# Scores in two 128-row passes over paired key parts, and compressed values padded to 128 rows

## The chip, the cores and the metric

One Trainium2 chip, eight cores. Each core computes 128 of the 1024 tokens of the output and runs the same program on its own window of the sequence. The time is that of the slowest core, in microseconds (us), as the device measures one execution.

## What is computed

One block of a model with 1024 tokens and width 1024: a norm, an input projection, two mixers side by side (sparse attention "NSA" with 8 query heads in 2 key groups, and a gated recurrence "HGRN2"), an output projection, and an MLP. The change is in the attention. For each head it needs scores against all keys of the sequence, against a window of the last 512, and against 63 compressed keys:

```python
s = jnp.einsum('bghqd,bgnd->bghqn', qb, kc).astype(jnp.float32) * scale      # compressed
p_cmp = masked_softmax(s, cmp_end[None, :] <= t[:, None])
o_cmp = jnp.einsum('bghqn,bgnd->bghqd', p_cmp.astype(dtype), vc)
...
s = jnp.einsum('bghqd,bgqkd->bghqk', qb, k_sel).astype(jnp.float32) * scale  # selected blocks
o_slc = jnp.einsum('bghqk,bgqkd->bghqd', p.astype(dtype), v_sel)
...
s = jnp.einsum('bghqd,bgkd->bghqk', qb, kwb).astype(jnp.float32) * scale     # window
o_win = jnp.einsum('bghqk,bgkd->bghqd', p.astype(dtype), vwb)
return (gb[..., 0:1] * o_cmp + gb[..., 1:2] * o_slc + gb[..., 2:3] * o_win).astype(dtype)
```

The head dimension is 64. All 16 blocks of 64 tokens are selected, so the second part is attention over all earlier tokens.

## The kernel before

Exact products are made from two parts: a value is split into a high part of type fp32r and a low part, the rest (`split_high` on ACT, `split_low` on DVE). `three_passes` (L1344) multiplies high by high, high by low and low by high, three matmuls into the same place of PSUM.

Keys are prepared in rows of tokens (`prep`: squares on ACT, norm and rotation on DVE), transposed on PE (`pre`), and copied out of PSUM: ACT writes the high part times a gain (L893), DVE the low part (L1161). `KT_H` and `KT_L` hold the two parts, the 64 dimensions of group 0 in partitions 0 to 63 and those of group 1 in 64 to 127; `QT_H` and `QT_L` hold the queries in the same way, and `kcT_H` and `kcT_L` the compressed keys. So a score matmul of one head contracts over 64 rows of the array.

There are 16 rounds, two for each head. An even round takes all 1024 tokens, an odd round the 640 tokens of the window and 64 compressed places. A round is: `scores` on PE (in an even round 3 passes for each of two spans of 512 columns; in an odd one 3 of 512, 3 of 128 and 3 of 64), `maximum` with the mask on DVE (L1121), exponential on ACT (L919), transposes of the probabilities on PE in two groups (L1488), copied back by ACT (first group) and DVE (second group, L1201), and `values` on PE (L1504), for the compressed part with 64 rows. Behind the values of every odd round DVE runs `finalize` (six small instructions, L1131 to L1145), ahead of the next round's maximum.

The order of all engines is written out by `schedule()` (L151). It lays the steps of attention between "fill" matmuls, the 19 projection units of 24 matmuls (`unit_step`, L1450); a round has 10 fills between scores and the first transposes, 6 to the second and 5 to the values. Weight splits, gates (DVE and ACT), and the steps of the recurrence (`tree`, `kT`, `state`) are put in between by due times. Each engine runs its part of that list strictly in order, with semaphores between them. Ahead of the rounds stand the preparations: `pre vc`, `pre kw`, `prep k1`, `pre kc`, `prep q`, `hidden`, `pre ks`, `compressed`, `pre q`. A `pre` on PE waits until the copies of the one before it are out of PSUM banks 4 and 5. `hidden` multiplies with compression weights whose loads on SP's queue each wait for an earlier split. From L1625 on the output projection and the MLP follow, with weights that are loaded into a ring of 14 places and split by ACT and DVE.

Of the kernel before, what the change touches and what calls it, by code (L numbers as in the profile page):

```python
# [13 lines left out]
P = 128  # L14
# [136 lines left out]
def schedule():  # L151
# [79 lines left out]
    fill(15)  # L231
    out.append(("pre", "kw"))
    out.append(("prep", "k1"))
# [11 lines left out]
    out.append(("compressed", 0))  # L245
    fill(11)
    out.append(("pre", "q"))
    fill(8)
# [73 lines left out]
def program(nc, xT, x_own, w_b, w_main, w_cmp, c_small, c_rope, c_masks, c_tree, out):  # L322
# [87 lines left out]
    kcT_H = sb("cmp_kT_high", [P, NCP], F32R, take(4 * NCP))  # L410
    kcT_L = sb("cmp_kT_low", [P, NCP], F32R, take(4 * NCP))
    vcx = sb("cmp_v", [NCP, NG, DK + 1], F32, take(8 * (DK + 1)))
# [24 lines left out]
    pool_set, table_loaded = sem("pool_set"), sem("table_loaded")  # L437
# [9 lines left out]
    pre_full, pre_act, pre_rest = sem("rows_transposed"), sem("rowsT_by_act"), sem("rest_of_rowsT_out")  # L447
    pe_out, lb_step, lb_exp = sem("pe_columns_out"), sem("lb_step"), sem("lb_exp")
# [156 lines left out]
    def pre_to(name, which):  # L605

        if name == "q":
            return (QT_H, QT_L)[which][:, :, :].rearrange("p i t -> p (i t)"), 0
        return (KT_H, KT_L)[which], NT * P if name == "kw" else 0

# [69 lines left out]
    with nc.Block() as block:  # L680
# [60 lines left out]
        @block.gpsimd  # L741
        def _(pool):
            pool.memset(eps[:], EPS).then_inc(pool_set, 1)
            pool.memset(ones[:], 1.0).then_inc(pool_set, 1)
            pool.memset(zero[:], 0.0).then_inc(pool_set, 1)
            pool.memset(V[:, :, :, DK:DK + 1], 1.0).then_inc(pool_set, 1)
            pool.memset(vcx[:, :, DK:DK + 1], 1.0).then_inc(pool_set, 1)

            pool.wait_ge(acc_step, KC - 1)
            pool.memset(hid[:, :, :, NCMP:NCP], 0.0).then_inc(pool_set, 1)  # L750
            for stage, i in SCHEDULE:
                if stage == "tree" and 1 <= i < len(LEVELS):
                    l = i - 1
                    if l:
                        pool.wait_ge(f_up, l)
                    else:
                        pool.wait_ge(f_ready, HH)
                        pool.wait_ge(pre_full, pre_count_full("ks", 2))
                    a, b = f_pairs(l)
                    dst = hF[l + 1][:, :]  # L760
                    dst = dst.rearrange("p (h n c) -> p h n c", h=HH, c=1) if l == 0 else dst.unsqueeze(2)
                    pool.tensor_tensor(dst, a, b, ALU.mult).then_inc(f_up, 1)
        @block.scalar
        def _(act):
# [87 lines left out]
            for stage, i in SCHEDULE:  # L852
# [27 lines left out]
                elif stage == "pre":  # L880
                    if i in ("vc", "kc"):
                        act.wait_ge(pre_full, pre_count_full(i, 1))
                        if i == "kc":
                            pair_tokens(lambda o, v, rows: act.activation(o, v, ACT.Copy, scale=gain_col("kc", rows)), pre_act, 1, 0)
                        else:
                            pair_tokens(lambda o, v, rows: copy(o, v), pre_act, 0, 0)
                            act.wait_ge(pre_full, pre_count_full(i, 2))
                            pair_tokens(lambda o, v, rows: copy(o, v), pre_rest, 0, 1)
                    else:
                        to, c0 = pre_to(i, 0)  # L890
                        for n, (bank, w, c) in enumerate(pre_banks(i)):
                            act.wait_ge(pre_full, pre_count_full(i, n + 1))
                            act.activation(to[:, c0 + c:c0 + c + w], ps[:, bank, 0:w], ACT.Copy, scale=gain_col(i)).then_inc(pre_act, 1)  # L893
# [6 lines left out]
                elif stage == "compressed":  # L900
                    act.wait_ge(cmp_full, 1)
                    act.wait_ge(pool_set, 5)
                    copy(vcx[:, :, 0:DK], ps[0:NCP, 6, P:2 * P].rearrange("p (g d) -> p g d", g=NG)).then_inc(cmp_act, 1)
                    act.wait_ge(cmp_full, 2)
                    for g in range(NG):
                        copy(kcT_H[g * DK:(g + 1) * DK, :], ps[g * DK:(g + 1) * DK, 7, g * NCP:(g + 1) * NCP]).then_inc(cmp_act, 1)
# [83 lines left out]
        def _(dve):  # L990
# [156 lines left out]
            for stage, i in SCHEDULE:  # L1147
# [4 lines left out]
                elif stage == "pre":  # L1152
                    if i == "kc":
                        dve.wait_ge(pre_full, pre_count_full(i, 2))
                        dve.wait_ge(ht_low, KC)
                        pair_tokens(lambda o, v, rows: dve.tensor_scalar(o, v, gain_col("kc", rows), None, ALU.mult), pre_rest, 1, 1)
                    elif i != "vc":
                        (to, c0), (hi, _) = pre_to(i, 1), pre_to(i, 0)
                        for n, (bank, w, c) in enumerate(pre_banks(i)):
                            dve.wait_ge(pre_act, pre_count(i, 0) + n + 1)  # L1160
                            dve.scalar_tensor_tensor(to[:, c0 + c:c0 + c + w], ps[:, bank, 0:w], gain_col(i),  # L1161
                                                     hi[:, c0 + c:c0 + c + w].bitcast(F32), ALU.mult, ALU.subtract).then_inc(pre_rest, 1)
# [8 lines left out]
                elif stage == "compressed":  # L1171
                    for g in range(NG):
                        dve.wait_ge(cmp_act, 2 + g)
                        dve.tensor_tensor(kcT_L[g * DK:(g + 1) * DK, :], ps[g * DK:(g + 1) * DK, 7, g * NCP:(g + 1) * NCP],
                                          kcT_H[g * DK:(g + 1) * DK, :].bitcast(F32), ALU.subtract).then_inc(cmp_dve, 1)
# [167 lines left out]
        def _(pe):  # L1343
# [114 lines left out]
            def scores(r):  # L1458
                h = r // 2
                g, i = divmod(h, HPG)  # L1460
                rows = slice(g * DK, (g + 1) * DK)
                q = [x[rows, i, :] for x in (QT_H, QT_L)]
# [9 lines left out]
                for b, w in enumerate(spans):  # L1472
                    keys = [x[rows, c0 + b * BW:c0 + b * BW + w] for x in (KT_H, KT_L)]
                    ins = three_passes(ps[:, 2 + b, 0:w], q, keys, True, True)
                if r % 2:
                    keys = [x[rows, :] for x in (kcT_H, kcT_L)]
                    ins = three_passes(ps[:, 3, WIN - BW:WIN - BW + NCP], q, keys, True, True)
# [13 lines left out]
            def values(r):  # L1491
# [5 lines left out]
                if r == 0:  # L1497
                    pe.wait_ge(cmp_act, 3)
# [10 lines left out]
            for stage, i in SCHEDULE:  # L1509
# [4 lines left out]
                elif stage == "pre":  # L1514
                    before = PRES.index(i)
                    if before:
                        pe.wait_ge(pre_act, pre_count(i, 0))
                        pe.wait_ge(pre_rest, pre_count(i, 0))
# [235 lines left out]
```

## Time and profile before

| what | value |
|---|---|
| median of 3 runs | 389.17 us (388.89 to 389.32) |
| the profiled execution | 391.32 us |
| its span, slowest core (3) | 389.5 us, the cores lie between 386.0 and 389.5 |
| PE busy | 376.6 us, 97% |
| PE weight loads busy | 313.8 us, 81% |
| DVE busy | 258.1 us, 66% |
| ACT busy | 196.4 us, 50% |
| chain that ended last | PE 80%, DVE 11%, DMA 4%, ACT 3% |

The span runs from the first to the last instruction of the slowest core; the execution's time also has what lies around it. PE's busy time is modelled from pipelined matmuls: one that starts 0.23 us behind another can be shown as 0.39 us long, so distances of starts are what a matmul costs, and a 97% share does not say that every microsecond of PE is needed. The other engines' busy times are those of the instructions. The chain is followed back from the last instruction, at each step to what released it.

### The profile page before, as it was taken

The page shows a single profiled execution, that of the slowest core. Times are in us where ns is not written, and L with a number is a line of the kernel's source. Part 1 is how long each engine was busy: PE and PEld are TensorE (multiplying, and loading weights), DVE is VectorE, ACT ScalarE, POOL GpSimd, SP SyncE. Part 2 cuts the span into 40 slices and gives each one's busy share as a digit, 9 for nine tenths or more (in the row PEclk, how much of TensorE's full clock was granted, in tenths as well). Part 3 has the DMA queues.
Part 4 walks back from the last instruction along what each step waited for, and adds up shares of the span by engine and source line. Part 5 has one row for each costly group of instructions (what it writes and reads, how often), then busy time and mean ns, then how long its engine had stood idle before and what let it go on. Part 6 is the DMA issues. An engine that isn't in the chain of part 4 may idle for free.

```text
span 389.5 us, 5361 instructions; the slowest of 8 cores (386.0 to 389.5 us)
## 1 busy us (share of the span) xinstructions
PE 376.6 (97%) x2017; PEld 313.8 (81%) x2017; DVE 258.1 (66%) x473; ACT 196.4 (50%) x291; POOL 6.4 (2%) x16
## 2 busy tenths in 40 slices
PE   8799999999999899999999999999979999999996
PEld 6688888888778687887888988888856888888885
DVE  2698237989438674768445432326898989999981
ACT  3876144763253322255122121225867999999660
POOL 0000000000000000032000000000000000000000
PEclk9899999999999999999999999999999999999999
DMA  7997301303603211022432032221467999999951
GB/s 204 328 330 227 109 1 56 122 40 107 218 1 109 108 56 54 9 84 78 149 110 108 2 108 109 108 109 41 174 214 198 299 322 354 340 332 305 340 216 54
DMA packets 17449, 60.67 MB, mean 156 GB/s; under 512 B 2064, under 2 KB 2320, under 8 KB 17424
## 3 DMA queue, kind: packets, MB, share of 16 engines
q1 hardware_dynamic: 17136, 60.07, 46.4%
q8 instruction: 16, 0.26, 0.3%
q10 hardware_dynamic: 288, 0.26, 0.3%
q14 instruction: 9, 0.07, 0.1%
HBM read 59.80 MB, written 0.52 MB: 155 GB/s over the span
## 4 chain that ended last, share of the span: by engine, by line
PE 80%; DVE 11%; DMA 4%; ACT 3%; issue 2%; SPq 0%; ACTq 0%; DVEq 0%
PE ps L1347 43%; PE ps L1450 21%; PE ps L1504 5%; PE ps L1488 3%; DVE w_low L541 3%; DMA w_raw<-w_main 2%; DMA w_raw<-w_cmp 2%; PE ps L1583 2%; PE ps L1603 2%; ACT probs L919 1%; DVE v_low L541 1%; DVE ps L1121 1%; PE ps L1674 1%; PE ps L1593 1%; PE ps L1529 1%
## 5 line engine op out<-in xcount | busy, mean ns | idle before, releaser
L541 DVE TENSOR_TENSOR v_low<-v_raw,v_high 128x1024 fp32r<-128x1024 f32 x68 | 79.5, 1219 | 4.2 <-ACT v_high L765 3.9
L765 ACT ACTIVATE v_high<-v_raw 128x1024 fp32r<-128x1024 f32 x68 | 68.0, 1054 | 6.2 <-DMA v_raw<-w_main 6.0
L919 ACT ACTIVATE probs<-ps,negmax 128x1024 f32<-128x1024 f32 (+2 forms) x24 | 16.9, 740 | 92.9 <-DVE negmax L1121 92.9
L541 DVE TENSOR_TENSOR w_low<-w_raw,w_high 128x1024 fp32r<-128x1024 f32 (+1 forms) x32 | 36.8, 1170 | 10.2 <-ACT w_high L765 10.1
L1347 PE MATMUL ps<-w_high,hT_high 128*128 128x512 f32 (+2 forms) x104 | 37.4, 360 | 2.5 <-DVE w_low L541 2.0
L1347 PE MATMUL ps<-w_low,hT_high 128*128 128x512 f32 (+2 forms) x104 | 37.0, 356 | 0.0
L1347 PE MATMUL ps<-w_high,hT_low 128*128 128x512 f32 (+2 forms) x104 | 36.9, 355 | 0.0
L1450 PE MATMUL ps<-w_low,hT_high 128*128 128x512 f32 x88 | 36.5, 415 | 0.0
L765 ACT ACTIVATE w_high<-w_raw 128x1024 fp32r<-128x1024 f32 (+1 forms) x32 | 31.6, 1010 | 9.7 <-PE ps L1347 5.9
L1450 PE MATMUL ps<-w_high,hT_high 128*128 128x512 f32 x88 | 36.4, 414 | 0.0
L1450 PE MATMUL ps<-w_high,hT_low 128*128 128x512 f32 x88 | 35.7, 405 | 0.0
L1121 DVE CUSTOM_DVE_ANT_0 ps<-ps,masks 128x1024 f32<-128x1024 f32 (+2 forms) x24 | 17.9, 774 | 19.8 <-PE ps L1347 19.7
L1347 PE MATMUL ps<-v_high,x1T_high 128*128 128x512 f32 x64 | 26.0, 406 | 0.8 <-DVE x1T_low L1304 0.6
L1504 PEld LDWEIGHTS ps<-v_rows,probs_T 128*128 128x128 f32 x208 | 25.4, 191 | 1.7 <-issue 0.5
L1450 PE MATMUL ps<-hT_low,w_high 128*128 128x512 f32 x64 | 26.2, 409 | 0.0
L1450 PE MATMUL ps<-hT_high,w_high 128*128 128x512 f32 x64 | 25.9, 404 | 0.0
L1450 PE MATMUL ps<-hT_high,w_low 128*128 128x512 f32 x64 | 25.3, 395 | 0.0
L1504 PE MATMUL ps<-v_rows,probs_T 128*128 128x65 f32 x208 | 25.0, 271 | 0.1
L1347 PE MATMUL ps<-v_high,x1T_low 128*128 128x512 f32 x64 | 25.1, 391 | 0.0
L1347 PE MATMUL ps<-v_high,hiddenT_high 128*128 128x512 f32 x64 | 25.0, 391 | 0.0
L1347 PE MATMUL ps<-v_low,x1T_high 128*128 128x512 f32 x64 | 25.0, 390 | 0.0
L1347 PE MATMUL ps<-v_high,hiddenT_low 128*128 128x512 f32 x64 | 24.9, 389 | 0.0
(216 smaller groups left out, 712.2 us busy)
## 6 DMA issues: line engine op xcount, KB each, us to landing
v_raw<-w_main SPq DMA_DIRECT2D x68, 512.0 KB, 9.1
w_raw<-w_main SPq DMA_DIRECT2D x28, 512.0 KB, 4.3
x_raw<-xT SPq DMA_DIRECT2D x7, 512.0 KB, 11.3
w_raw<-w_cmp SPq DMA_DIRECT2D x4, 512.0 KB, 4.7
w_raw<-w_b SPq DMA_DIRECT2D x4, 280.0 KB, 9.8
x<-x_own SPq DMA_DIRECT2D x1, 512.0 KB, 6.2
out<-x SPq DMA_DIRECT2D x2, 256.0 KB, 2.0
tree_masks<-c_tree SPq DMA_DIRECT2D x1, 448.0 KB, 4.6
```

What stands on the lines that cost most here:

```text
L541: eng.tensor_tensor(low[:, 0:w], raw[:, 0:w], high[:, 0:w].bitcast(F32), ALU.subtract).then_inc(split_low_done, 1)
L765: copy = lambda o, i: act.activation(o, i, ACT.Copy)
L919: ins = act.activation(probs[:, c:c + w], SCORES[:, c:c + w], ACT.Exp, bias=negmax[:, 2 * i + n:2 * i + n + 1], scale=-1.0)
L1121: ins = dve.tensor_tensor_reduce(sv, sv, masks[:, m:m + w], -1.0, 3.0e38, ALU.add, ALU.min, negmax[:, 2 * r + n:2 * r + n + 1])
L1347: ins = nc.tensor.matmul(o, a[i], b[j], start=first and n == 0, stop=last and n == 2, skip_group_check=True)
L1450: ins = nc.tensor.matmul(o, a, b, start=s == 0, stop=s == UNIT_MM - 1, skip_group_check=True)
L1488: ins = nc.tensor.transpose(ps[0:keys, 4, n * P:(n + 1) * P], probs[:, c:c + keys], eye)
L1504: ins = nc.tensor.matmul(ps[:, 6, o:o + DK + 1], pT[0:keys, n // 4, n % 4 * P:(n % 4 + 1) * P], v, start=n == 0 or tiles[n - 1][3] != whic ...
L1529: ins = nc.tensor.transpose(ps[:, 4 + n // 4, n % 4 * P:(n % 4 + 1) * P], src, eye)
L1583: ins = nc.tensor.matmul(ps[:, 7, h * P:(h + 1) * P], hk[:, h, :], (qf if i == 0 else hq)[:, h, :], start=True, stop=True, skip_group_chec ...
L1593: ins = nc.tensor.transpose(ps[:, 5, h * P:(h + 1) * P], f[:, h, i * P:(i + 1) * P], eye)
L1603: ins = nc.tensor.matmul(ps[:, 7, cols], kdT[:, i % 2, cols], vs_[:, i % 2, cols], start=i == 0 and h == 0, stop=i == OWN - 1, skip_group_ ...
```

## The change

- The high and low parts of the keys of one group now lie in one tile of 128 partitions: `KT[g]` has the high part in the group's own 64 partitions and the low part in the other 64. The same holds for the compressed keys (`kcT[:, g, :]`).
- `QT_H[g]` has the high part of the queries in both halves, `QT_L[g]` the low part in the group's own half and zeros in the other. Two passes of 128 rows, `QT_H[g]` and `QT_L[g]` against the same keys, give the three products of before.
- ACT and DVE write keys and queries for each group separately, 64 partitions at a time; low parts of keys go to the other half. ACT also writes the zeros and the second copy of the high queries. PE waits for these (`q_twice`) ahead of rounds 0 and 8.
- The compressed values `vcx` get 128 rows, the added ones zeroed by POOL, and the last value matmul of an odd round contracts over 128 rows.
- `prep k1` moves ahead of `pre kw`. Of the fills around `pre q`, 8 now stand ahead and 11 behind it (11 and 8 before). `pre q` on PE waits only for the first bank of `ks`.

```diff
+    out.append(("prep", "k1"))
     out.append(("pre", "kw"))
-    out.append(("prep", "k1"))
...
+    fill(8)
+    out.append(("pre", "q"))
     fill(11)
-    out.append(("pre", "q"))
-    fill(8)
...
-    KT_H = sb("kT_high", [P, (NT + NW) * P], F32R, KT_AT)
-    KT_L = sb("kT_low", [P, (NT + NW) * P], F32R, KT_AT + 6656)
-    QT_H = sb("qT_high", [P, HPG, P], F32R, QT_AT)
-    QT_L = sb("qT_low", [P, HPG, P], F32R, QT_AT + 2048)
+    KT = [sb(f"kT_{g}", [P, (NT + NW) * P], F32R, KT_AT + 6656 * g) for g in range(NG)]
+    QT_H = [sb(f"qT_high_{g}", [P, HPG, P], F32R, QT_AT + 2048 * g) for g in range(NG)]
+    QT_L = [sb(f"qT_low_{g}", [P, HPG, P], F32R, (KDT_AT, QROW_AT)[g]) for g in range(NG)]
...
+            pool.wait_ge(pool_set, 4)
+            pool.memset(vcx[NCP:P, :, :], 0.0).then_inc(rest_zero, 1)
+            pool.wait_ge(rest_zero, 1)
+            pool.memset(vcx[0:NCP, :, DK:DK + 1], 1.0).then_inc(pool_set, 1)
...
+                            for g in range(NG):
+                                own = group_rows(g)
+                                ins = act.activation(to[g][own, c0 + c:c0 + c + w], ps[own, bank, 0:w], ACT.Copy, scale=gain_col(i, own))
+                            ins.then_inc(pre_act, 1)
+                            if i == "q":
+                                for g in range(NG):
+                                    act.activation(QT_L[g][group_rows(1 - g), :, :].rearrange("p i t -> p (i t)"),
+                                                   eye[group_rows(1 - g), 0:1].to_broadcast([DK, BW]), ACT.Copy, scale=0.0).then_inc(q_twice, 1)
+                                act.wait_ge(pre_act, pre_count("q", 1))
+                                for g in range(NG):
+                                    copy(to[g][group_rows(1 - g), :], to[g][group_rows(g), :].bitcast(F32)).then_inc(q_twice, 1)
...
+                            for g in range(NG):
+                                own, cols = group_rows(g), slice(c0 + c, c0 + c + w)
+                                if i == "q":
+                                    low, high = (x[g][own, :, :].rearrange("p i t -> p (i t)") for x in (QT_L, QT_H))
+                                else:
+                                    low, high = KT[g][group_rows(1 - g), cols], KT[g][own, cols]
+                                ins = dve.scalar_tensor_tensor(low, ps[own, bank, 0:w], gain_col(i, own), high.bitcast(F32), ALU.mult,
+                                                               ALU.subtract)
+                            ins.then_inc(pre_rest, 1)
...
+                if r % (2 * HPG) == 0:
+                    pe.wait_ge(q_twice, NG + g + 1)
+
+                def both_passes(o, keys, cols):
+                    nc.tensor.matmul(o, QT_H[g][:, i, :], keys[:, cols], start=True, stop=False, skip_group_check=True)
+                    return nc.tensor.matmul(o, QT_L[g][:, i, :], keys[:, cols], start=False, stop=True, skip_group_check=True)
...
-                    keys = [x[rows, c0 + b * BW:c0 + b * BW + w] for x in (KT_H, KT_L)]
-                    ins = three_passes(ps[:, 2 + b, 0:w], q, keys, True, True)
+                    ins = both_passes(ps[:, 2 + b, 0:w], KT[g], slice(c0 + b * BW, c0 + b * BW + w))
...
-                    ins = nc.tensor.matmul(ps[:, 6, o:o + DK + 1], pT[0:keys, n // 4, n % 4 * P:(n % 4 + 1) * P], v,
+                    ins = nc.tensor.matmul(ps[:, 6, o:o + DK + 1], pT[:, n // 4, n % 4 * P:(n % 4 + 1) * P], v,
...
+                        through = pre_count(i, 0) - (1 if i == "q" else 0)
+                        pe.wait_ge(pre_act, through)
+                        pe.wait_ge(pre_rest, through)
```

## Rows read from the trace of the kernel before

**Rows 1.** Stage table, first eight rounds: window, length, engine busy (count), PE clock, DMA.

```profile
108.90:182.70 73.80, 72.53 (x402) 59.33 (x402) 48.44 (x85) 29.86 (x40) 5.88 (x6) 1.00 0.17 58
```

**Rows 2.** PE timeline, round 4: start us, length us, engine, line, operation, output<-inputs.

```profile
145.66 0.43 PE L1504 MATMUL ps<-cmp_v,probs_T 64*128 64x65 f32 x2
145.91 0.48 PE L1347 MATMUL ps<-kT_high,qT_high 64*128 64x512 f32 x1
...
147.13 0.39 PE L1347 MATMUL ps<-kT_high,qT_low 64*128 64x512 f32 x1
147.45 0.50 PE L1450 MATMUL ps<-hT_high,w_high 128*128 128x512 f32 x1
147.79 0.40 PE L1450 MATMUL ps<-hT_low,w_high 128*128 128x512 f32 x1
148.02 0.39 PE L1450 MATMUL ps<-hT_high,w_low 128*128 128x512 f32 x1
...
150.05 0.66 PE L1488 MATMUL ps<-constants,probs 128*128 128x128 f32 x4
150.47 0.48 PE L1450 MATMUL ps<-hT_low,w_high 128*128 128x512 f32 x1
```

**Rows 3.** PE timeline, round 5: first and last small score pass, transposes.

```profile
156.16 0.22 PE L1347 MATMUL ps<-kT_high,qT_high 64*128 64x128 f32 x1
...
156.64 0.27 PE L1347 MATMUL ps<-cmp_kT_high,qT_low 64*128 64x64 f32 x1
...
159.25 0.60 PE L1488 MATMUL ps<-constants,probs 128*128 128x128 f32 x4
```

**Rows 4.** DVE timeline ahead of round 4's maximum: first instruction of finalize, the maximum.

```profile
146.13 0.18 DVE L1131 RECIPROCAL coef<-ps 128x3 f32<-128x3 f32 x1
...
147.56 1.23 DVE L1121 CUSTOM_DVE_ANT_0 ps<-ps,masks 128x1024 f32<-128x1024 f32 x1
```

**Rows 5.** ACT timeline: exponentials of rounds 4, 5 and 12 (last: what ACT waited for).

```profile
148.88 1.12 ACT L919 ACTIVATE probs<-ps,negmax 128x1024 f32<-128x1024 f32 x1 [5.40 <-DVE negmax L1121]
...
158.06 1.00 ACT L919 ACTIVATE probs<-ps,negmax 128x640 f32<-128x640 f32 x2 [6.62 <-DVE negmax L1121]
...
232.62 1.12 ACT L919 ACTIVATE probs<-ps,negmax 128x1024 f32<-128x1024 f32 x1 [7.13 <-DVE negmax L1121]
```

**Rows 6.** PE timeline: first transposes of rounds 2 and 12.

```profile
132.09 0.66 PE L1488 MATMUL ps<-constants,probs 128*128 128x128 f32 x4 [1.01 <-ACT probs L919]
...
233.99 0.60 PE L1488 MATMUL ps<-constants,probs 128*128 128x128 f32 x4
```

**Rows 7.** PE timeline: last values of round 9, first score of round 10 (group 1).

```profile
206.20 0.32 PE L1504 MATMUL ps<-cmp_v,probs_T 64*128 64x65 f32 x1
206.20 0.49 PE L1347 MATMUL ps<-kT_high,qT_high 64*128 64x512 f32 x1
```

**Rows 8.** DVE timeline: low parts of the window keys.

```profile
81.44 1.01 DVE L1161 SCALAR_TENSOR_TENSOR kT_low<-ps,constants,kT_high 128x512 fp32r<-128x512 f32 x2 [0.54 <-ACT kT_high L893]
```

**Rows 9.** PE timeline: transposes of the kc rows, first score of round 0.

```profile
89.05 1.07 PE L1529 MATMUL ps<-constants,k_rows 128*128 128x128 f32 x8 [0.59 <-DVE k_rows L1056]
...
108.99 0.49 PE L1347 MATMUL ps<-kT_high,qT_high 64*128 64x512 f32 x1
```

**Rows 10.** ACT timeline: high parts of the selected keys and of the queries.

```profile
103.03 1.27 ACT L893 ACTIVATE kT_high<-ps,constants 128x512 fp32r<-128x512 f32 x2 [1.52 <-PE ps L1529]
...
107.25 0.69 ACT L893 ACTIVATE qT_high<-ps,constants 128x512 fp32r<-128x512 f32 x1 [2.45 <-PE ps L1529]
```

**Rows 11.** PE timeline: the first matmul behind PE's longest wait.

```profile
12.28 0.50 PE L1347 MATMUL ps<-w_high,hT_high 128*128 128x512 f32 x1 [2.05 <-DVE w_low L541]
```

**Rows 12.** Stage table, five microseconds behind that wait; columns as in rows 1.

```profile
15.00:20.00 5.00, 5.00 (x26) 4.32 (x26) 4.05 (x4) 4.20 (x4) 0.00 (x0) 0.79 1.01 341
```

**Rows 13.** DVE timeline: the last splits, the first half of the output.

```profile
374.67 4.98 DVE L541 TENSOR_TENSOR v_low<-v_raw,v_high 128x1024 fp32r<-128x1024 f32 x4 [1.04 <-ACT v_high L765]
383.63 0.75 DVE L1340 SCALAR_TENSOR_TENSOR x<-ps,x_root_squared,x 128x512 f32<-128x512 f32 x1 [3.98 <-PE ps L1347]
```

More of the change, by code:

```diff
@@ L409, in program @@
     masks = sb("masks", [P, S + NW * P + NCP], BF16, take(2 * (S + NW * P + NCP)))
-    kcT_H = sb("cmp_kT_high", [P, NCP], F32R, take(4 * NCP))
-    kcT_L = sb("cmp_kT_low", [P, NCP], F32R, take(4 * NCP))
-    vcx = sb("cmp_v", [NCP, NG, DK + 1], F32, take(8 * (DK + 1)))
+    kcT = sb("cmp_kT", [P, NG, NCP], F32R, take(4 * NG * NCP))
+    vcx = sb("cmp_v", [P, NG, DK + 1], F32, take(8 * (DK + 1)))
     cst = sb("constants", [P, NCST], F32, take(4 * NCST))
@@ L603, in pre_banks, with group_rows @@
         return [(4 + b, min(4, n - 4 * b) * P, 4 * b * P) for b in range((n + 3) // 4)]
[L605 to L609, printed above, removed]
+    def group_rows(g):
+        return slice(g * DK, (g + 1) * DK)
     def bank_of_unit(idx):
@@ L889, in _ @@
                     else:
-                        to, c0 = pre_to(i, 0)
+                        c0 = NT * P if i == "kw" else 0
                         for n, (bank, w, c) in enumerate(pre_banks(i)):
                             act.wait_ge(pre_full, pre_count_full(i, n + 1))
-                            act.activation(to[:, c0 + c:c0 + c + w], ps[:, bank, 0:w], ACT.Copy, scale=gain_col(i)).then_inc(pre_act, 1)
+                            to = [QT_H[g][:, :, :].rearrange("p i t -> p (i t)") if i == "q" else KT[g] for g in range(NG)]
+                            for g in range(NG):
[9 more added lines that the diff above has]
+                                    copy(to[g][group_rows(1 - g), :], to[g][group_rows(g), :].bitcast(F32)).then_inc(q_twice, 1)
                 elif stage == "hidden":
@@ L902, in _ @@
                     act.wait_ge(pool_set, 5)
-                    copy(vcx[:, :, 0:DK], ps[0:NCP, 6, P:2 * P].rearrange("p (g d) -> p g d", g=NG)).then_inc(cmp_act, 1)
+                    copy(vcx[0:NCP, :, 0:DK], ps[0:NCP, 6, P:2 * P].rearrange("p (g d) -> p g d", g=NG)).then_inc(cmp_act, 1)
                     act.wait_ge(cmp_full, 2)
-                    for g in range(NG):
-                        copy(kcT_H[g * DK:(g + 1) * DK, :], ps[g * DK:(g + 1) * DK, 7, g * NCP:(g + 1) * NCP]).then_inc(cmp_act, 1)
+                    copy(kcT[:, :, :].rearrange("p g n -> p (g n)"), ps[:, 7, 0:NG * NCP]).then_inc(cmp_act, 1)
                 elif stage == "gate_tanh":
@@ L1157, in _ @@
                     elif i != "vc":
-                        (to, c0), (hi, _) = pre_to(i, 1), pre_to(i, 0)
+                        c0 = NT * P if i == "kw" else 0
                         for n, (bank, w, c) in enumerate(pre_banks(i)):
                             dve.wait_ge(pre_act, pre_count(i, 0) + n + 1)
-                            dve.scalar_tensor_tensor(to[:, c0 + c:c0 + c + w], ps[:, bank, 0:w], gain_col(i),
-                                                     hi[:, c0 + c:c0 + c + w].bitcast(F32), ALU.mult, ALU.subtract).then_inc(pre_rest, 1)
+                            for g in range(NG):
[7 more added lines that the diff above has]
+                            ins.then_inc(pre_rest, 1)
                 elif stage == "hidden":
@@ L1472, in scores @@
                 for b, w in enumerate(spans):
-                    keys = [x[rows, c0 + b * BW:c0 + b * BW + w] for x in (KT_H, KT_L)]
-                    ins = three_passes(ps[:, 2 + b, 0:w], q, keys, True, True)
+                    ins = both_passes(ps[:, 2 + b, 0:w], KT[g], slice(c0 + b * BW, c0 + b * BW + w))
                 if r % 2:
-                    keys = [x[rows, :] for x in (kcT_H, kcT_L)]
-                    ins = three_passes(ps[:, 3, WIN - BW:WIN - BW + NCP], q, keys, True, True)
+                    ins = both_passes(ps[:, 3, WIN - BW:WIN - BW + NCP], kcT[:, g, :], slice(0, NCP))
                 ins.then_inc(sc_full, 1)
```

17 lines of the change are left out of this document (7 added, 10 removed).

## The prediction

> **What bounds the kernel now.** I read the page first: the table above has PE busy for 97% of the span and carrying 80% of the chain that ended last. A share over the whole span says little about one edit, so next come the stages. All sixteen rounds (scores, maximum, exponential, transposes, values) begin at about 109 us. In the first half of them PE is busy for 72.53 of 73.80 us at the full clock (2.4 GHz) [rows 1], so on the whole a PE instruction that is removed there counts. But the busy time of PE overlaps itself; the timelines of PE, DVE and ACT, round by round, tell what a round really waits for.
>
> A round runs: scores on PE, maximum on DVE, exponential on ACT, transposes on PE. While DVE and ACT work, PE has ten "fill" matmuls of the projection units. Round 4 [rows 2]: the scores start at 145.91, the last of six passes at 147.13, the fill at 147.45, and the transposes at 150.05. DVE ran without a pause from the finalize of head 1 (146.13) into the maximum at 147.56 [rows 4], and ACT's exponential took 148.88 to 150.00 [rows 5]. So the transposes wait for ACT, ACT for DVE, and DVE for its own queue. Round 5 [rows 3]: the exponential runs from 158.06 to 159.06 [rows 5] and PE arrives at 159.25, so here PE is late, by 0.19 us, or 0.14 with the 0.05 us that round 4 shows from ACT's end to PE's start. The two kinds have to be summed apart.
>
> **The change, part by part.** *Score passes.* Today's 512-column passes of 64 rows start 0.22 to 0.23 us apart, and fills of 128 rows 0.23 apart (147.79, 148.02) [rows 2]. Rows of the array cost nothing; a pass is priced by its columns. An even round has six such passes and keeps four: the end of the scores moves up by 2 x 0.225 = 0.45. An odd round drops one of three 512-column passes (0.23) and two of six small ones, which start 0.48 us apart from first to last (156.16 to 156.64, five steps) [rows 3]: 2 x 0.10. Sum 0.43; I use 0.45 for both.
>
> *Return to 128 rows.* After a 64-row pass the next fill starts 0.32 later instead of 0.23, and the one behind it 0.34 later instead of 0.23 (147.13, 147.45, 147.79) [rows 2]: 0.20 us per round that should vanish when everything has 128 rows. The bound from below is nothing, if it is no matter of rows. I take 0.20, since the fills differ from these scores in nothing else that the rows show. The Trainium skill, "TensorEngine Tiling (Array Packing)", Key Properties, says that changing the tiling mode drains TensorE. By that rule the entry would pay too, which would add some 0.2 us to each round that PE sets.
>
> *Padded compressed values.* In rounds of group 1 the first score pass starts at the same moment as the first of two 64-row value passes, 206.20 [rows 7]; in round 4 it starts 0.25 later (145.66 to 145.91) [rows 2]. The two use different halves of the rows. Padded to 128 rows this overlap is lost: 0.2 us in rounds 8, 10, 12 and 14, which leaves 0.25 of the 0.45. The Trainium skill, "TensorE: Matmul & The Clock Gate", Part 3, says that matmuls on different row groups run at the same time; the trace agrees, and it speaks against padding.
>
> *What of it counts, by round.* Scores that end earlier also let the fill begin earlier, so PE comes to the transposes 0.65 earlier (0.45 in even rounds of group 1), while the exponential comes earlier only by what DVE allows.
> - Round 0: no finalize is ahead of the maximum, so it follows the scores: 0.45.
> - Rounds 2, 4, 6, 7 and 8: DVE sets the maximum (round 2: PE already waits 1.01 us at 132.09 [rows 6]; round 4 above; 7 and 8 carry weight splits ahead of the maximum). Gain 0; PE only waits longer.
> - Rounds 1, 3 and 5: 0.45, and of the 0.20 only the slack of 0.14: 3 x 0.59 = 1.77.
> - Rounds 9, 11, 13 and 15: trees, transposes and state matmuls stand between scores and transposes, so ACT is done early: 4 x 0.65 = 2.6.
> - Rounds 10 and 14: PE sets the pace too, 2 x 0.45 = 0.9. Round 12: the exponential ends at 233.74 [rows 5], PE comes at 233.99 [rows 6]: 0.2 at most.
> - The last values and the fill behind them: 0.15.
> Sum 6.07 us.
>
> *Preparation, the price.* Every copy that had 128 rows is now one for each group, with the same columns. DVE's two window-key instructions took 1.01 us from 81.44 [rows 8]; four take some 1.8. The swap puts the preparation of k1 ahead of them, and DVE starts no later than now (ACT's squares take the place of its copies). But the transposes of kc at 89.05, which already wait for DVE [rows 9], need both parts, so they come 0.8 later. Weight splits, compressed keys and queries follow on the same queue, and the load of the last compression weights waits for the split behind it: all move by 0.8. Two instructions of that size on ACT take 1.27, that is 0.6 each [rows 10]; for the queries ACT has five in a row (two high parts, two zero parts, one copy) before round 0 may start. Its first one moves from 107.25 by +0.8 and, with 8 fills ahead of the transposes where 11 stood, by -3 x 0.23: 107.36. Five times 0.6, 0.1 for the last one's end and 0.05 to PE give 110.5 against 108.99 now [rows 9]: 1.5 us lost, 0.8 of it as waiting behind the 11 fills, which hide only the first part. Bounds: nothing, if half the rows cost half the time; 2.6, if each costs 0.75 and nothing overlaps. I take 1.5, because the columns set the time in all these rows. The zeroing on POOL is one small instruction more at the very start, ahead of one that waits for all the squares anyway: nothing. The waits added on PE are in front of scores 0 and 8; only the first one binds.
>
> *Sum.* 6.07 - 1.5 = 4.6 us. What follows the rounds is ordered by PE or paced by it, and the loads wait for splits that move along, so I let all of it through. The profiled execution took 391.32 us, its span is 389.5 and 1.8 us lie around it; the difference applies to it (386.7) as to the median: 389.17 - 4.6 = 384.6.
>
> **Rivals.** (a) *The 0.20 behind the scores has nothing to do with rows.* Speaking for it: a fill behind transposes of 128 rows is long as well, 0.48 at 150.47 against 0.50 behind the scores and 0.39 to 0.40 elsewhere [rows 2]. Then 3 x 0.14 + 6 x 0.20 = 1.6 us fall away: 386.2.
> (b) *The loads of the last stage are the bound.* The last splits end on DVE at 379.65, and the first half of the output starts at 383.63 [rows 13]; less the three passes of the last pair (0.8), the data have a lead of 3.2. If the loads did not move along at all, the gain would stop there: 386.0. Against it: every load waits for a split, and the splits for PE.
> (c) *More than I count.* If half-row copies are cheap, or DVE's queue opens, up to 16 x 0.6 = 9.6 without a loss: 379.6; I put this case at 380 to 383.
> (d) *Slower: the clock.* PE will stand still more: about 1.5 us ahead of the kc transposes, 0.8 ahead of round 0, 1.8 in round 2, some 0.9 in rounds 4, 6, 7 and 8. On core 3 PE waited 2.05 us at 12.28 [rows 11], and then the granted clock was 0.79 over five microseconds, part of them at 1.2 GHz [rows 12]: 1.05 us lost in that window alone. Six such falls would cost 6.3 and give 390.9; five are where it turns slower. Against it: the wait of 1.01 us in round 2 passed at 1.00 [rows 1, 6].
> (e) *Preparation dearer.* The upper bound of 2.6 with rival (a): 4.5 - 2.6 = 1.9, 387.3; with a further wait for the queries, no change. That the passes do not get fewer, or a 128-row pass is slower, is excluded by [rows 2].
>
> **How the numbers follow.** A measurement of this kernel can tell about 0.2% (0.8 us) from no change. Chances: forecast 0.54, (a) 0.15, (b) 0.07, (c) 0.12, (e) 0.06, of which half ends within 0.2%, (d) 0.06. Faster 0.91, same 0.03, slower 0.06. The range takes in (a), (b), most of (e) and the nearer part of (c): 382.0 to 387.2.
>
> **What would show it.** In the changed profile: score passes with 128 rows at 0.23 us, four in an even round; the fill behind them 0.23 later, and the next again 0.23 (else (a)); transposes in rounds 2, 4, 6, 7 and 8 with longer waits for ACT; the start of kc's transposes about 0.8 later and of round 0 about 1.5; the first score of group 1 behind the padded values, not beside them; ACT's waits for loads behind 357 us no longer than now (else (b)); clock at 1.00 in all rounds (else (d)). Wrong it would be if DVE set the odd rounds too, or the preparation cost over 3 us.

## The result and the profile after

The changed kernel takes 384.21 us (median of 4 runs, 384.01 to 385.86) against 389.10 us (388.89 to 389.32) for the kernel before on the same chip: a ratio of 0.9886, 95% interval 0.9872 to 0.9901. That is 4.9 us less; 384.6 was forecast, with a range of 382.0 to 387.2. The profiled execution took 385.86 us, with a span of 384.0 us on core 2 (cores: 381.0 to 384.0).

The page of the changed kernel: span, busy times, chain.

```profile
span 384.0 us, 5297 instructions; the slowest of 8 cores (381.0 to 384.0 us)
PE 365.5 (95%) x1977; PEld 306.7 (80%) x1977; DVE 261.6 (68%) x478; ACT 202.1 (53%) x299; POOL 6.7 (2%) x17
PE 80%; DVE 10%; ACT 4%; DMA 3%; issue 2%; SPq 0%; DVEq 0%; ACTq 0%
```

PE lost 11.1 us of busy time (376.6 before) and the span of this pair 5.5: about half of what was taken from PE counts, and PE is now idle where it was not. DVE and ACT have some 4 and 6 us more to do. The stage table shows the idle time; this is the stretch of the first eight rounds, with the columns of [rows 1]:

```profile
110.40:181.60 71.20, 66.69 (x382) 55.71 (x383) 48.20 (x85) 30.58 (x42) 5.88 (x6) 1.00 0.18 60
```

PE stands still for 4.5 of 71.2 us, where it stood for 1.3 of 73.8 [rows 1], and the clock is still 1.00. Where it waits, the timeline of PE tells (columns as in [rows 2]; the bracket is the idle time ahead of the instruction and what ended it):

```profile
90.28 1.07 PE L1550 MATMUL ps<-constants,k_rows 128*128 128x128 f32 x8 [1.75 <-issue]
...
94.17 7.31 PE L1565 MATMUL ps<-cmp_pairs,w_raw 128*128 128x131 f32 x64
...
110.54 0.50 PE L1482 MATMUL ps<-kT,qT_high 128*128 128x512 f32 x1 [0.77 <-ACT qT_high L764]
...
132.50 0.66 PE L1508 MATMUL ps<-constants,probs 128*128 128x128 f32 x4 [1.79 <-ACT probs L928]
...
145.48 0.47 PE L1482 MATMUL ps<-kT,qT_high 128*128 128x512 f32 x1
145.79 0.39 PE L1483 MATMUL ps<-kT,qT_low 128*128 128x512 f32 x1
146.02 0.40 PE L1482 MATMUL ps<-kT,qT_high 128*128 128x512 f32 x1
146.26 0.39 PE L1483 MATMUL ps<-kT,qT_low 128*128 128x512 f32 x1
146.49 0.40 PE L1467 MATMUL ps<-hT_high,w_high 128*128 128x512 f32 x1
146.72 0.40 PE L1467 MATMUL ps<-hT_low,w_high 128*128 128x512 f32 x1
...
149.60 0.66 PE L1508 MATMUL ps<-constants,probs 128*128 128x128 f32 x4 [0.65 <-ACT probs L928]
...
154.78 0.48 PE L1482 MATMUL ps<-kT,qT_high 128*128 128x512 f32 x1
...
155.69 0.47 PE L1467 MATMUL ps<-hT_high,w_high 128*128 128x512 f32 x1
156.01 0.39 PE L1467 MATMUL ps<-hT_low,w_high 128*128 128x512 f32 x1
...
158.10 0.62 PE L1508 MATMUL ps<-constants,probs 128*128 128x128 f32 x4
...
204.19 0.39 PE L1524 MATMUL ps<-cmp_v,probs_T 128*128 128x65 f32 x2
204.39 0.48 PE L1482 MATMUL ps<-kT,qT_high 128*128 128x512 f32 x1
```

Round 4 has four passes, 0.23 us apart behind the first, and the fills behind them start 0.23 apart at once; before, they came 0.32 and 0.34 apart [rows 2]. The transposes wait 0.65 for ACT, 1.79 in round 2 (1.01 before [rows 6]). Round 10's first score starts 0.20 behind the first of the two padded value passes; before, it started together with the first of the two [rows 7]. DVE and ACT:

```profile
87.92 2.26 DVE L1176 SCALAR_TENSOR_TENSOR kT<-ps,constants,kT 64x512 fp32r<-64x512 f32 x4
...
145.80 0.17 DVE L1140 RECIPROCAL coef<-ps 128x3 f32<-128x3 f32 x1
...
147.12 1.22 DVE L1130 CUSTOM_DVE_ANT_0 ps<-ps,masks 128x1024 f32<-128x1024 f32 x1
...
378.01 0.75 DVE L1357 SCALAR_TENSOR_TENSOR x<-ps,x_root_squared,x 128x512 f32<-128x512 f32 x1 [3.25 <-PE ps L1364]
```

```profile
107.29 1.38 ACT L895 ACTIVATE qT_high<-ps,constants 64x512 fp32r<-64x512 f32 x2 [0.45 <-PE ps L1550]
108.57 1.27 ACT L899 ACTIVATE qT_low<-constants 64x512 fp32r<-64x512 f32 x2
109.86 1.28 ACT L764 ACTIVATE qT_high<-qT_high 64x512 fp32r<-64x512 f32 x2
```

The four half-row window-key instructions take 2.26 us on DVE, where two of full height took 1.01 [rows 8]. By groups of one form (behind the count: busy us, mean ns of one, idle us before), before and after:

```profile
L1161 DVE SCALAR_TENSOR_TENSOR kT_low<-ps,constants,kT_high 128x512 fp32r<-128x512 f32 x1 | 0.8, 751 | 0.5 <-ACT kT_high L893 0.5
L1161 DVE SCALAR_TENSOR_TENSOR kT_low<-ps,constants,kT_high 128x128 fp32r<-128x128 f32 x1 | 0.3, 343 | 0.0
```

```profile
L1176 DVE SCALAR_TENSOR_TENSOR kT<-ps,constants,kT 64x512 fp32r<-64x512 f32 x2 | 1.5, 750 | 0.0
L1176 DVE SCALAR_TENSOR_TENSOR kT<-ps,constants,kT 64x128 fp32r<-64x128 f32 x2 | 0.7, 349 | 0.0
```

One instruction takes the same time on half the partitions, and there are twice as many. Also, the two of before overlapped by 0.09, while each of the four starts 0.01 to 0.03 behind the end of the one ahead. In round 4 the maximum (147.12) still stands behind the finalize that begins at 145.80, as in [rows 4], although the scores end 0.5 us ahead of it.

Round by round, the gain is how much nearer the first transposes of a round come to those of the round before, taken from the starts in the two timelines. (The two cores stand 0.07 us apart before the changed part, which is taken off.)

| stretch | forecast, us | in the trace, us |
|---|---|---|
| start of round 0 | 1.5 later | 1.48 later on these two cores (110.54 against 108.99 [rows 9]); 2.16 as the median of the eight |
| round 0 | 0.45 | 0.45 |
| rounds 1, 3, 5 | 0.59 each | 0.72, 0.71, 0.70 |
| rounds 2, 4, 6, 7, 8 | 0 | -0.03, 0.15, 0.03, 0.01, 0.01 |
| rounds 9, 11, 13, 15 | 0.65 each | 0.71, 0.72, 0.67, 0.71 |
| rounds 10, 14 | 0.45 each | 0.60, 0.55 |
| round 12 | 0.2 | 0.36 |
| rounds 0 to 15 | 5.92 | 7.07 |

At the transposes of round 15 the changed kernel is 7.07 - 1.48 = 5.59 ahead on these two cores, at the first half of the output 5.69 (378.01 against 383.63 [rows 13]).

The 1.48 is not what the change costs. Core 3 of the kernel before stood 0.40 us for a weight load inside its compression matmuls, the block that takes 7.31 us at 94.17 above. There it took 7.97 us, on six of the other seven cores 7.31 to 7.34. Core 0, which had no such wait in either kernel, shows the price. First core 3 before, then core 0 before (transposes of vc, first score), then core 0 of the changed kernel:

```profile
98.85 2.06 PE L1544 MATMUL ps<-cmp_pairs,w_raw 128*128 128x131 f32 x16 [0.40 <-DMA w_raw<-w_cmp]
```

```profile
73.67 1.04 PE L1529 MATMUL ps<-constants,vc_rows 128*128 128x128 f32 x8
...
106.28 0.49 PE L1347 MATMUL ps<-kT_high,qT_high 64*128 64x512 f32 x1
```

```profile
73.76 1.04 PE L1550 MATMUL ps<-constants,vc_rows 128*128 128x128 f32 x8
...
108.57 0.50 PE L1482 MATMUL ps<-kT,qT_high 128*128 128x512 f32 x1 [0.75 <-ACT qT_high L764]
```

From the vc transposes to round 0 it takes 34.81 us instead of 32.61: 2.2 later; the medians over the eight cores give 2.16. It isn't the change that takes the load's wait away: one core of the `pre q` variant below stands 0.38 us at the same place. From round 0 to round 15 the eight cores of each of the two kernels agree within 0.12 us, so the gains by round stand. In sum the change gives 7.07 - 2.16 = 4.9 us, as the medians of all runs do.

### The profile page after: what moved, and what is told of

It reads as the page before. It is cut to its first block, busy times and chain, and to the rows that moved or that the text cites. A ratio compares the mean times of both kernels' runs of the same rounds, so it can differ in the third digit from the quotient of the medians.

```text
span 384.0 us, 5297 instructions; the slowest of 8 cores (381.0 to 384.0 us)
## 1 busy us (share of the span) xinstructions
PE 365.5 (95%) x1977; PEld 306.7 (80%) x1977; DVE 261.6 (68%) x478; ACT 202.1 (53%) x299; POOL 6.7 (2%) x17
## 4 chain that ended last, share of the span: by engine, by line
PE 80%; DVE 10%; ACT 4%; DMA 3%; issue 2%; SPq 0%; DVEq 0%; ACTq 0%
PE ps L1364 39%; PE ps L1467 21%; PE ps L1524 5%; PE ps L1508 4%; DMA w_raw<-w_main 2%; DVE w_low L540 2%; PE ps L1565 2%; ACT probs L928 2%; DVE ps L1130 2%; PE ps L1624 2%; PE ps L1604 2%; DMA tree_masks<-c_tree 1%; PE ps L1482 1%; DVE v_low L540 1%; PE ps L1483 1%
```

## The experiments

Four questions: which rounds the missing passes count in, what the padding costs, what the preparation costs, and what stands in the way in the rounds that gained nothing. Times are medians; the kernel before took 389.25 us beside most of them, and 389.07 beside the two made from the kernel before and the one with both edits at the end. In the traces, "later" is measured against the kernel that was edited, with the start of the vc transposes (about 75 us) laid on each other; for the padded kernel before, with the start of round 0, because of the weight load on core 3.

**Which rounds count.** One edit, for three sets of rounds: the first pass is made twice, so that a round has as many passes as before, but of 128 rows.

```diff
 def both_passes(o, keys, cols):
+    if r in ROUNDS_TAKEN:   # all sixteen; 2, 4, 6, 7, 8; 9, 11, 13, 15
+        nc.tensor.matmul(o, QT_H[g][:, i, :], keys[:, cols], start=True, stop=True, skip_group_check=True)
     nc.tensor.matmul(o, QT_H[g][:, i, :], keys[:, cols], start=True, stop=False, skip_group_check=True)
```

All rounds:

> The changed kernel with a third 128-row score pass put back in every round (a repetition of the first, whose result is overwritten), so that it has as many passes as before but no 64-row pass. Theory (the dropped passes are what pays, 0.45 us in each round that PE sets): rounds 0, 1, 3, 5, 9, 10, 11, 13, 14 and 15 lose 0.45 each and round 12 some 0.2, 4.7 us in all, 388.9 us. Rival (the return from 64 to 128 rows is what pays): little is lost, at most 2 us, under 386.2.

Measured: 388.69 us, ratio to before 0.999 (0.9971 to 1.0008). With the passes given back, 4.5 of the 4.9 us are gone. What is left of the change (matmuls of one height, that is all on 128 rows of the array, padded values, the longer preparation) is in sum worth nothing that can be told from zero.

Rounds 2, 4, 6, 7 and 8, in which DVE was said to set the maximum:

> The changed kernel with the third pass put back in rounds 2, 4, 6, 7 and 8 alone. Theory (DVE's queue sets the maximum there, and PE waits 0.65 to 1.8 us ahead of the transposes): nothing is lost, 384.2 us within 0.3, and PE's waits for ACT in these rounds shrink by 0.45. Rival (PE sets every round): 5 x 0.45 = 2.2 us, 386.4.

Measured: 384.08 us, 0.987 (0.9845 to 0.9896), as the changed kernel. The PE timeline of round 4 in this kernel (core 1), first fill behind the scores and first transposes:

```profile
144.91 0.39 PE L1467 MATMUL ps<-hT_high,w_high 128*128 128x512 f32 x1
...
147.60 0.66 PE L1510 MATMUL ps<-constants,probs 128*128 128x128 f32 x4 [0.27 <-ACT probs L928]
```

This core's start stands 2.05 us ahead of that of the profile above, so the fill comes 0.47 later (144.91 + 2.05 against 146.49), and the transposes only 0.05 later (147.60 + 2.05 against 149.60): the wait took it, and shrank from 0.65 to 0.27. The extra passes of these five rounds, 5 x 0.45 = 2.2 us of PE, are free: at round 15 this kernel is 0.07 later.

Rounds 9, 11, 13 and 15, in which PE was said to set the pace:

> The changed kernel with the third pass put back in rounds 9, 11, 13 and 15 alone. Theory (PE sets these rounds): 4 x 0.45 = 1.8 us lost, 386.0 us. Rival (rounds wait for DVE and ACT, as the even ones do): nothing, 384.2.

Measured: 386.11 us, 0.9917 (0.9896 to 0.9937): 1.9 us more than the changed kernel. In its trace each of the four rounds moves the first transposes by 0.42 to 0.47, 1.79 us from round 8 to round 15, and nothing takes that back. The two kinds of rounds are therefore told apart as the prediction had them.

**Padded values.** Compressed values multiplied over 64 rows again, all else as changed (lines shortened):

```diff
-    ... + [(WIN, NCP, vcx[:, g, :], 2)]
+    ... + [(WIN, NCP, vcx[0:NCP, g, :], 2)]
-    nc.tensor.matmul(ps[:, 6, o:o + DK + 1], pT[:, n // 4, ...], v,
+    nc.tensor.matmul(ps[:, 6, o:o + DK + 1], pT[0:keys, n // 4, ...], v,
```

> The changed kernel with the compressed values of the odd rounds contracted over 64 rows again, scores still over 128. Theory (a return from 64 rows costs some 0.2 us, and no score of 64 rows is there any more to run beside): 0.1 to 0.2 us lost in rounds 10 and 14 and behind round 15, less in 12, nothing in rounds 2 to 8, 0.3 to 0.8 us in all, 384.5 to 385.0. Rival (padding costs, by the lost overlap): 0.6 us gained, 383.6.

Measured: 385.00 us, 0.9896 (0.9875 to 0.9918). The interval still holds the changed kernel's 0.9886, so the time alone doesn't decide. The trace does: with 64-row values the first score comes 0.26 to 0.27 later behind the start of the values in every even round from round 2 on; in rounds 2 to 8 the wait for DVE takes most of it, and 0.88 us are left at round 15 (0.8 by the medians of the cores). And the reverse, padded values in the kernel before, whose scores have 64 rows (lines shortened; the added rows are zeroed on POOL as in the change):

```diff
-    vcx = sb("cmp_v", [NCP, NG, DK + 1], F32, take(8 * (DK + 1)))
+    vcx = sb("cmp_v", [P, NG, DK + 1], F32, take(8 * (DK + 1)))
...
-    nc.tensor.matmul(ps[:, 6, o:o + DK + 1], pT[0:keys, n // 4, ...], v,
+    nc.tensor.matmul(ps[:, 6, o:o + DK + 1], pT[:, n // 4, ...], v,
```

> The kernel before with nothing but the compressed values padded to 128 rows. Theory (padding takes away the overlap of the last 64-row values with the first 64-row scores of group 1): 0.2 us lost in rounds 10 and 14, up to 0.2 in 12, 0.15 gained behind round 15, 389.4 us. Rival (padding saves a return from 64 rows in each odd round): 0.5 us gained, 388.6.

Measured: 389.73 us, 1.0008 (0.9993 to 1.0023): no difference by time. In its trace the first scores of rounds 8, 10, 12 and 14 come 0.21 to 0.22 later each, the others 0.04 earlier or the same; 0.68 us of it arrives at round 15. Two PE timelines at the start of round 10, of the kernel with 64-row values and of the padded kernel before:

```profile
202.57 0.43 PE L1524 MATMUL ps<-cmp_v,probs_T 64*128 64x65 f32 x2
202.94 0.50 PE L1482 MATMUL ps<-kT,qT_high 128*128 128x512 f32 x1
203.28 0.40 PE L1483 MATMUL ps<-kT,qT_low 128*128 128x512 f32 x1
```

```profile
203.48 0.39 PE L1508 MATMUL ps<-cmp_v,probs_T 128*128 128x65 f32 x2
203.80 0.50 PE L1351 MATMUL ps<-kT_high,qT_high 64*128 64x512 f32 x1
```

From the first of two 128-row value passes to a score of 64 rows it takes 0.32 (203.48 to 203.80); to one of 128 rows 0.20 (204.19 to 204.39 in the changed kernel). So going from 128 to 64 rows costs 0.12 us, which the prediction had left at nothing. From 64-row values back to 128 rows it takes 0.37, and the second pass 0.34 instead of 0.31. Padding pays only together with the scores of 128 rows: then neither change of height is left in a round.

**The preparation.** Two edits undo the order of `schedule()`, one at a time. `prep k1` behind `pre kw`, as before:

```diff
-    out.append(("prep", "k1"))
     out.append(("pre", "kw"))
+    out.append(("prep", "k1"))
```

> The changed kernel with the preparation of k1 behind the window keys again. Theory (the transposes of kc wait for both on DVE, and with k1 behind, DVE first waits for ACT's four half-row copies and squares): kc's transposes 0.4 to 0.5 us later, all of it reaches the end, 384.7 us. Rival (the order is of no matter, since DVE has the same work): 384.2. Second rival (putting k1 ahead was the loss): 383.8.

Measured: 386.10 us, 0.9909 (0.9888 to 0.9931), 1.9 us more than the changed kernel and four times the expected loss. The PE timeline of this kernel's core 3 shows where:

```profile
89.55 1.13 PE L1550 MATMUL ps<-constants,k_rows 128*128 128x128 f32 x8 [2.45 <-DVE k_rows L1065]
...
90.91 0.63 PE L1467 MATMUL ps<-hT_low,w_high 128*128 128x512 f32 x1
91.34 0.63 PE L1467 MATMUL ps<-hT_high,w_low 128*128 128x512 f32 x1
...
94.11 0.40 PE L1467 MATMUL ps<-hT_high,w_high 128*128 128x512 f32 x1
94.35 0.39 PE L1467 MATMUL ps<-hT_low,w_high 128*128 128x512 f32 x1
```

The transposes of kc wait 2.45 instead of 1.75, the 0.7 that the longer queue explains. But the fills from 90.91 on start 0.43 apart, and only those from 94.11 on 0.23 again. The stage table of the same core:

```profile
90.00:94.00 4.00, 4.00 (x15) 3.25 (x14) 3.92 (x7) 2.51 (x5) 0.00 (x0) 0.57 0.41 132
```

The granted clock is 0.57 of full speed in these four microseconds: part of the stretch, which PE entered after 2.45 us without work, ran at the lower level of 1.2 GHz. From the first fill to the compression matmuls it takes 4.66 us (90.37 to 95.03) against 3.07 (91.10 to 94.17), so 1.6 us go there, and 0.7 + 1.6 = 2.3 is what round 0 and round 15 are later by. It is the mechanism of rival (d), at a place where the rival had put it. It isn't certain to come: in the same run cores 4, 5 and 6 waited 2.46 and kept a clock of 1.00 from 89 to 94 us, while cores 0 to 3 and 7, after 2.45, show 0.66 to 0.75. In the changed kernel, with 1.75 to 1.76, all eight cores show 1.00 there, and so do all cores in the traces of seven other variants in this document that keep this order (waits of 1.75 to 1.77). The swap thus saves the wait of 0.7 and, on the cores that set the time of this execution, the slower clock behind it; that the median of all runs lost 1.9 fits both together and not the wait alone.

`pre q` behind 11 fills instead of 8:

```diff
-    fill(8)
-    out.append(("pre", "q"))
     fill(11)
+    out.append(("pre", "q"))
+    fill(8)
```

> The changed kernel with 11 fills ahead of the query transposes and 8 behind, as before. Theory (round 0 waits for ACT's row of query copies, which starts 3 fills later): round 0 starts 0.7 us later, 384.9 us. Rival (another wait sets round 0, the low parts on DVE or PE's own fills): under 0.2 us, 384.2.

Measured: 384.46 us, 0.9871 (0.9847 to 0.9895), 0.25 more than the changed kernel, which two medians can't tell apart. In the trace round 0 starts 0.55 later and round 15 0.58 later: somewhat less than the 3 x 0.23 = 0.69 of the three fills ahead of `pre q`.

Only group 0's zeros and copy ahead of round 0, those of group 1 behind (`zeros` and `copy` stand for the ACT instructions of the change):

```diff
-    for g in range(NG): zeros(g)
-    act.wait_ge(pre_act, pre_count("q", 1))
-    for g in range(NG): copy(g)
+    act.wait_ge(pre_act, pre_count("q", 1))
+    for g in range(NG): zeros(g); copy(g)
...
-    pe.wait_ge(q_twice, NG + g + 1)
+    pe.wait_ge(q_twice, 2 * (g + 1))
```

> The changed kernel with the query copies in another order: zeros and second copy of group 0 first, then those of group 1, and round 0 waits for group 0 alone. Theory (round 0 waits for the fifth instruction in ACT's row, now the fourth): round 0 starts 0.6 us earlier and that reaches the end, 383.6 us. Rival (it is absorbed in a later round that waits for DVE, such as 2): 384.2.

Measured: 383.98 us, 0.9856 (0.9829 to 0.9883): 0.2 less, within the spread of the medians. In the trace round 0 starts 0.22 earlier, round 15 0.21. ACT's part for group 0 ends one instruction (0.63 us) earlier, but the scores also need the low parts of the queries, which DVE writes, and these are now the last to come (the profile of the last kernel below shows it): a wait that had ended just ahead of the one removed took its place.

**What holds the rounds that gained nothing.** DVE runs the finalize of a head ahead of the next round's maximum, in the order of its queue. This edit puts it behind that maximum:

```diff
 # DVE, maximum, at its end:
+    if i % 2 == 0 and i:
+        finalize(i // 2 - 1)
...
-    elif stage == "values" and i % 2:
+    elif stage == "values" and i == ROUNDS - 1:
```

> The changed kernel with DVE's finalize of a head behind the maximum of the next even round, not ahead of it. Theory (finalize and splits ahead of the maximum are what rounds 2, 4, 6 and 8 wait for): gains of 1.3, 0.4, 0.6 and 1.1 us, 3.4 in all, 380.8 us. Rival (these rounds wait for the scores or for ACT, and DVE only seems to be late): under 0.5 us, 384.0.

Measured: 381.22 us, 0.9787 (0.9756 to 0.9817): 3.0 less than the changed kernel, with four runs that lie between 380.09 and 382.27. DVE and PE in round 4:

```profile
143.57 1.23 DVE L1130 CUSTOM_DVE_ANT_0 ps<-ps,masks 128x1024 f32<-128x1024 f32 x1 [0.82 <-PE ps L1485]
144.72 0.17 DVE L1140 RECIPROCAL coef<-ps 128x3 f32<-128x3 f32 x1
```

```profile
146.06 0.44 PE L1510 MATMUL ps<-constants,probs 128*128 128x128 f32 x2 [0.26 <-ACT probs L928]
```

Now the maximum waits 0.82 for the scores, where before finished scores waited for DVE, and PE's wait fell from 0.65 to 0.26. By the starts of the maximum, rounds 2, 4, 6 and 8 gain 1.3, 0.4, 0.6 and 1.3 us, and with 0.3 in round 12 it is 3.86 at round 15. The same edit alone, on the kernel before:

> The kernel before with finalize behind the maximum. Theory (DVE was late in the even rounds already): round 2 gains 1.0 us, round 8 some 0.6 to 1.1, rounds 4 and 6 nothing, since scores of three passes end together with finalize: 1.5 to 2.1 us, 387.0 to 387.6 us. Rival (the even rounds became bound by DVE only through the change): 389.1.

Measured: 387.58 us, 0.9949 (0.993 to 0.9968): 1.5 less than before. The change alone gives 4.9, the finalize alone 1.5, both 8.0: the rest of 1.6 (2.2 in the traces at round 15: 4.97 and 1.69 alone, 8.82 with both, medians of the eight cores) exists only together. The likely reason is that in rounds 2 to 8 fewer passes can count only when DVE is free, and DVE's freedom only counts as far as the scores are there.

Both that edit and group 0 first:

> The changed kernel with finalize behind the maximum and with the query copies of group 0 first. Theory (the two waits lie behind one another on the path): the two gains add, 0.6 + 3.4 = 4.0 us, 380.2 us. Rival (a shorter start is taken up by a round that waits for DVE): 380.8.

Measured: 379.70 us, 0.9749 (0.9724 to 0.9774), which beats both kernels: 9.4 us under the one before, 4.5 under the changed one. Its timelines at round 0 on core 3, of ACT, of DVE and of PE:

```profile
107.27 0.63 ACT L764 ACTIVATE qT_high<-qT_high 64x512 fp32r<-64x512 f32 x1
```

```profile
106.62 1.51 DVE L1175 SCALAR_TENSOR_TENSOR qT_low<-ps,constants,qT_high 64x512 fp32r<-64x512 f32 x2
```

```profile
108.24 0.47 PE L1483 MATMUL ps<-kT,qT_high 128*128 128x512 f32 x1 [0.54 <-ACT qT_high L764]
```

ACT's copy for group 0 ends at 107.90 and DVE's two low parts at 108.13, so the scores at 108.24 follow DVE, though the profile's bracket names ACT. The trace of this kernel is 4.1 ahead of the changed kernel at round 15, 0.25 of it from the start of round 0, the rest from the finalize. By the medians this kernel is 1.5 under the one with the finalize edit alone, but the runs of that one spread over 2.2 us, so that the traces' 0.25 is the better figure for group 0 first.

## Why the prediction was right, and where it wasn't

The forecast of 384.6 was 0.4 us above the median, by two misses that nearly cancel: the rounds gave 7.07 where 5.92 stood, and the preparation cost 2.16 where 1.5 stood. So the mechanism was right, which passes go and which rounds they count in, but the agreement to 0.4 is in part luck.

The pair of profiled executions (391.32 and 385.86) differs by 5.5, the medians by 4.9. Core 3 of the kernel before had the weight load (its compression block 0.66 longer). Both profiled runs lie above their medians, by 2.2 and 1.7, and the slowest core of each had a slower clock early on: between 8 and 30 us the granted clock was 0.92 on core 3 before, which waited 2.05 at 12.28 [rows 11], and 0.92 on core 2 of the changed kernel, which waited 2.00 at 12.37, so part of that stretch ran at 1.2 GHz. Six of the eight cores of each show 1.00 there.

- *Passes priced by columns, rows free.* Right. From the first score to the first fill round 4 takes 1.01 instead of 1.54, round 5 0.91 instead of 1.48. Giving the passes back takes 4.5 us back.
- *Return to 128 rows, 0.20.* Right for the even rounds (0.09 + 0.11), so rival (a) falls. In odd rounds the second part doesn't come: behind passes of 64 columns the fill still starts 0.32 ahead of the next (155.69, 156.01).
- *Entry, left at nothing.* Wrong: one of the two terms that were mis-sized. It costs 0.12 from 128-row values (the padded kernel before), and in odd rounds its end makes up for the missing second part of the return: 0.57 + 0.02 + 0.12 = 0.71, where 0.65 stood. In rounds 1, 3 and 5 a gain of 0.59 was allowed because the exponential would become the bound; it came earlier too, and 0.70 to 0.72 got through. The Trainium skill, "TensorEngine Tiling (Array Packing)", Key Properties, has a change of mode drain TensorE. The runs agree that there is a price in both directions, 0.12 in and 0.20 out, less going in than the 0.2 by which the prediction had weighed the rule; that draining is what it pays for, they don't show.
- *Padded values lose an overlap of 0.2.* Right as to the loss, wrong as to its size for this kernel: in round 10 the score comes 1.26 us behind the start of the values (203.13 to 204.39), where it came 1.16 behind it before, so 0.10 is lost: the 0.22 of the overlap less the 0.12 of the entry, which is saved at the same place. With 64-row scores behind it, the lost overlap is the 0.2 that was said (0.21 to 0.22 per round of group 1). The Trainium skill, "TensorE: Matmul & The Clock Gate", Part 3, has matmuls of different row groups run at the same time. [rows 7] and the 0.21 to 0.22 of these runs agree. Padding still pays here, because it ends two changes of height.
- *Rounds 2, 4, 6, 7, 8 gain nothing.* Right: 0.17 in all, extra passes there are free, and in rounds 2, 4, 6 and 8 what holds them is the finalize (and weight splits) ahead of the maximum, as its move shows. Round 7 gained nothing there either: weight splits and a step of the recurrence stand ahead of its maximum (DVE runs them without a pause up to 174.18), and these weren't moved.
- *Round 12, 0.2 at most.* 0.36: 0.19 of slack, and the exponential came 0.17 earlier, which the bound had taken as fixed.
- *Preparation, 1.5.* Too small, the other mis-sized term: 2.16 as the median of the eight cores. That times on core 2 match the forecast (the first query instruction on ACT at 107.29, forecast 107.36; PE at 110.54, forecast 110.5) is luck, since the forecast counts from 107.25 on core 3, where the weight load had already taken 0.66. The steps, by the medians: the transposes of kc came 1.18 later, not 0.8, since the four DVE instructions took 2.26 where 1.8 stood. The three fills fewer ahead of the query transposes brought back 0.57, not 0.69. From ACT's first query instruction to round 0 it took 1.53 longer, where 3.15 - 1.74 = 1.41 had been counted (107.25 to 108.99 before is 1.74).
- *Rival (b), loads.* The waits of ACT for loads in the last stage add up to 6.9 us (before 6.0) and the gap ahead of the first half of the output shrank from 3.98 to 3.25, so the lead of the data did get 0.7 shorter, and the waits grew, against the sign named. But from round 15 to the first half of the output both kernels take 119.4 us (medians of the cores), so the whole gain reaches it.
- *Rival (d), the clock.* It did not happen in the changed kernel: 1.00 in all rounds, even behind the wait of 1.79 in round 2. It is real, though: with `prep k1` in its old place it took 1.6 us on core 3 of that kernel, the slowest. The prediction had priced the swap only as "DVE starts no later"; it didn't see that the 0.7 us of wait separates an order in which no core fell there from one in which five of eight did.
- *Rivals (c) and (e).* (c) named DVE's queue as what would bring 380 to 383 if it opened; it did not open by itself, and when opened by hand it gave 381.2. Of (e) one half came: the preparation was dearer, 2.16 and not 1.5, still under the bound of 2.6, but without rival (a), and the larger gain of the rounds made up for it.

## What to carry to other kernels

Sum a removed pass only over the rounds in which its engine is the last to arrive, and look in the others for what stands in the in-order queue of the engine that is; here moving six small instructions behind the maximum gave three more microseconds. If matmuls of 64 and of 128 rows alternate, count a price at each change of height, in both directions, before padding or splitting one of them alone. A copy of half the partitions costs as much as one of all, so a layout that splits by partitions doubles the copies ahead of it. And price a stretch on several cores: here the one core whose trace was read had a weight load of its own, and 0.66 us of it looked like a part of the change.

## What was not expected of the hardware

- A change of height costs PE 0.12 us going to 64 rows and about 0.20 coming back to 128; the first alone had been taken as nothing.
- Half the partitions were not cheaper: a DVE instruction with 512 columns took 0.75 us on 64 partitions and on 128, on ACT it was 1.38 for two of 64 against 0.69 for one of 128 [rows 10]. Four of 64 on DVE, whose output lies in the other half of the partitions, took 2.26, more than twice the 1.01 of two on 128, since they no longer overlapped.
- After a wait of 2.45 us the clock fell on five cores, at a price of 1.6 us on the slowest, and stayed at 1.00 on three others that had waited the same; after one of 1.75 us it stayed at 1.00 on all eight.
